# Three of the first seven transfers issued by ScalarE instead of SyncE, in a streaming encoder block on eight cores

### Which function is being tuned?

```python
def reference(x, norm_mix_g, w_in, conv_w, pool_w, pool_scale, w_out,
              norm_mlp_g, w_ff1, w_ff2, norm_final_g):
    for l in range(DEPTH):                      # DEPTH = 1
        xn = rmsnorm(x, norm_mix_g[l])
        proj = jnp.einsum('bsd,de->bse', xn, w_in[l])     # 1024 -> 2048
        h = proj[..., 0:CONV_WIDTH]                       # four parts of 512
        gate_b = proj[..., CONV_WIDTH:2 * CONV_WIDTH]
        gate_c = proj[..., 2 * CONV_WIDTH:3 * CONV_WIDTH]
        v = proj[..., 3 * CONV_WIDTH:]
        y_conv = short_gated_conv(h, gate_b, gate_c, conv_w[l])
        y_pool = multiscale_causal_pool(v, pool_w[l], pool_scale[l])
        y = jnp.concatenate([y_conv, y_pool], axis=-1)
        x = x + jnp.einsum('bse,ed->bsd', y, w_out[l])
        xn = rmsnorm(x, norm_mlp_g[l])
        hid = jnp.square(jax.nn.relu(jnp.einsum('bsd,df->bsf', xn, w_ff1[l])))   # 1024 -> 4096
        x = x + jnp.einsum('bsf,fd->bsd', hid, w_ff2[l])
    return rmsnorm(x, norm_final_g)
```

### Which lines change?

Three transfers are issued at the start of ScalarE's program, ahead of its first wait and its table load: v's block 1, `x_t_rest`, and v's blocks 4 and 5. SyncE issues the head, h's blocks 0 and 1, v's 2 and 3, v's 6 and 7, h's 2 and 3 and then the rest as before. Sources, destinations, sizes and semaphores stay. `load(t)` of SyncE issues transfer t; in this range transfer t is piece t. V_END is 5.

```diff
@@ block.sync
             sp.dma_start(front_and_raw[:, REST:FRONT + WIDE], head_in).then_inc(raw_landed[0], 16)
-            load(1)
             load(2)
-            sp.dma_start(front_and_raw[:, 0:REST], x_t_rest_in).then_inc(x_t_rest_landed, 16)
-            for n in range(3, V_END + 2):
+            load(3)
+            for n in range(V_END, V_END + 2):
                 load(n)
@@ block.scalar
         def _(act):
+            def load_first(t):
+                group = TRANSFERS[t]
+                act.dma_start(raw[:, in_raw(group.start, group.stop)], source(group)).then_inc(raw_landed[t % LANDINGS], 16)
+
+            load_first(1)
+            act.dma_start(front_and_raw[:, 0:REST], x_t_rest_in).then_inc(x_t_rest_landed, 16)
+            load_first(4)
             act.wait_ge(ones_ready, 1)
             nc.scalar.activation(root[:, 2:3], ones[:, 0:1], ACT.Sqrt).then_inc(table_loaded, 1)
```

### Where does the old version spend its time?

The page is one execution under the profiler, slowest core; times in us unless marked ns, Lnnn a source line. Parts: engine busy times, 40 slices in busy tenths (PEclk is TensorE's granted clock), DMA queues, the critical chain, the costliest instruction groups (busy, mean ns, idle before and its releaser), DMA issues.

```text
span 160.5 us, 2604 instructions; the slowest of 8 cores (159.1 to 160.5 us)
## 1 busy us (share of the span) xinstructions
PE 150.6 (94%) x712; PEld 124.3 (77%) x712; DVE 128.0 (80%) x151; ACT 117.8 (73%) x152; POOL 9.7 (6%) x25
## 2 busy tenths in 40 slices
PE   6995999999999999999999999999999999999940
PEld 6964888788878888788888888888888888879830
DVE  0666627778897989999996996989878888987962
ACT  3467609769999929598968959798868768968531
POOL 4371004000000000000000000000000000000030
PEclk9997899999999999999999999999999999999996
DMA  4999999999999999999999999999999999992003
GB/s 132 245 292 317 339 313 339 349 323 343 343 335 331 347 339 355 331 335 341 339 317 323 325 306 343 335 355 319 347 355 347 321 355 347 342 319 75 0 0 131
DMA packets 8333, 47.94 MB, mean 299 GB/s; under 512 B 960, under 2 KB 1216, under 8 KB 3456
## 3 DMA queue, kind: packets, MB, share of 16 engines
q1 hardware_dynamic: 8176, 47.52, 88.7%
q10 hardware_dynamic: 144, 0.26, 0.4%
HBM read 47.25 MB, written 0.52 MB: 298 GB/s over the span
## 4 chain that ended last, share of the span: by engine, by line
PE 65%; DMA 18%; DVE 5%; issue 5%; ACT 3%; SPq 1%; DVEq 0%; ACTq 0%
PE bank L760 50%; DMA raw<-weights 18%; DVE w_lo L510 4%; PE bank L773 4%; PE bank L792 3%; PE bank L795 3%; ACT w_hi L393 3%; PE bank L801 2%; PE bank L829 1%; PE bank L826 1%; PE bank L837 1%; PE bank L857 1%; PE bank L873 1%; SPq L312 1%; PE bank L846 0%
## 5 line engine op out<-in xcount | busy, mean ns | idle before, releaser
L510 DVE TENSOR_TENSOR w_lo<-raw,w_hi 128x1024 fp32r<-128x1024 f32 (+2 forms) x78 | 104.0, 1371 | 17.1 <-ACT w_hi L393 16.1
L393 ACT ACTIVATE w_hi<-raw 128x1024 fp32r<-128x1024 f32 (+2 forms) x78 | 87.4, 1161 | 15.2 <-DMA raw<-weights 12.9
L760 PE MATMUL bank<-w_hi,xt_hi 128*128 128x512 f32 x96 | 30.3, 409 | 1.8 <-ACT w_hi L393 1.8
L760 PE MATMUL bank<-w_lo,xt_hi 128*128 128x512 f32 x96 | 29.5, 399 | 0.1
L760 PE MATMUL bank<-w_hi,xt_lo 128*128 128x512 f32 x96 | 29.0, 396 | 0.0
L760 PE MATMUL bank<-w_lo,left_hi 128*128 128x512 f32 x72 | 22.0, 393 | 0.2 <-DVE w_lo L510 0.2
L760 PEld LDWEIGHTS bank<-w_lo,xt_hi 128*128 128x128 f32 x96 | 18.1, 192 | 5.0 <-issue 1.4
L760 PE MATMUL bank<-w_hi,left_lo 128*128 128x512 f32 x72 | 21.7, 391 | 0.0
L760 PE MATMUL bank<-w_hi,left_hi 128*128 128x512 f32 x72 | 21.6, 390 | 0.0
L760 PEld LDWEIGHTS bank<-w_hi,xt_lo 128*128 128x128 f32 x96 | 18.3, 191 | 4.1
L760 PEld LDWEIGHTS bank<-w_hi,xt_hi 128*128 128x128 f32 x96 | 17.3, 190 | 5.2 <-issue 2.2
(11 more groups left out here) (100 smaller groups left out, 108.0 us busy)
## 6 DMA issues: line engine op xcount, KB each, us to landing
raw<-weights SPq DMA_DIRECT2D x38, 1024.0 KB, 19.3
raw<-weights SPq DMA_DIRECT2D x10, 512.0 KB, 12.8
raw<-weights SPq DMA_DIRECT2D x3, 256.0 KB, 19.4
raw<-head SPq DMA_DIRECT2D x1, 480.0 KB, 4.0
raw<-x_t_rest SPq DMA_DIRECT2D x1, 384.0 KB, 7.6
pool_map_head_sb<-pool_map_head SPq DMA_DIRECT2D x1, 288.0 KB, 17.3
out<-mixer SPq DMA_DIRECT2D x2, 128.0 KB, 2.0
out<-mixer ACTq DMA_DIRECT2D x1, 256.0 KB, 2.2
```

Of the source, the lines that this page charges most:

```text
L393: nc.scalar.activation(w_hi[:, in_split(n)], raw[:, in_raw(n, n + 1)], ACT.Copy).then_inc(w_hi_ready, 1)
L510: nc.vector.tensor_tensor(w_lo[:, in_split(n)], raw[:, in_raw(n, n + 1)], w_hi[:, in_split(n)].bitcast(F32), ALU.subtract).then_inc(w_lo_r ...
L760: done = nc.tensor.matmul(target(p), stationary, moving, start=first and i == 0, stop=last and i == 3 * p.nk - 1)
```

### How fast was the old version?

| | |
|---|---|
| median time, slowest core | 161.66 us |
| the profiled execution's own time | 162.24 us |
| its span, first to last instruction (slowest core) | 160.5 us |
| spans of the eight cores | 159.1 to 160.5 us |
| TensorE (PE) busy | 150.6 us, 94% |
| VectorE (DVE) busy | 128.0 us, 80% |
| ScalarE (ACT) busy | 117.8 us, 73% |
| SyncE's DMA queue (q1) | 47.52 MB, 88.7% of 16 engines |
| ScalarE's DMA queue (q10) | 0.26 MB, 0.4% |
| mean granted TensorE clock, this core | 0.980 |

### Faster or slower?

New time over old: 1.0033, so close to no change.

The changed kernel takes 162.17 us (median of 8 runs, 162.08 to 162.49). Against the runs of the kernel before on the same chip the ratio is 1.0033, with a 95% interval of 1.0022 to 1.0044, which is 0.53 us of 161.7 us. Two of the 8 runs of the kernel before were disturbed (176.7 and 177.1 us) and are left out of that ratio.

A forecast was written before the change was run, and what follows sets the result against it. The prediction took TensorE to set the time, its start fixed by the landing of v's blocks 2 and 3. A 1.5 us later landing less 0.5 us from a fuller pipe gave +1.0 us: 162.7 us, range 160.6 to 164.6.

The forecast's parts named there:

- The saved issue time is worth nothing: At the start, blocks 2 and 3 are issued about 0.8 us earlier but stand behind other transfers; worth next to nothing.
- The order moves, taken at half: At the start, v's blocks 4 and 5 run beside 2 and 3, landing up to 2.9 us late; half taken, 1.5 us.
- 0.5 us back from a fuller pipe: In the start-up transfers, an estimated 0.5 us comes back from a fuller pipe, set against the 1.5 us delay.
- What moves TensorE's start moves the end by about as much: From 13.75 us TensorE hardly waits until the closing chain, so a shift of that moment shifts the end about equally.
- The lower clock: Behind TensorE's 1.8 us wait for blocks 2 and 3 the clock is 1.2 GHz; an earlier landing would remove part.
- The other side, 160.5 us: At the start, two queues fill DMA engines better, the landing comes a microsecond early, giving 160.5 us; chance of faster 0.34.

### Why was the prediction right, and which step of it failed?

The prediction was slower by 1.0 us, at 162.7 us, range 160.6 to 164.6. Measured was 162.17 us, a ratio of 1.0033 (1.0022 to 1.0044), slower by 0.53 us.

**The main cause.** Issued from two engines, the first transfers share the DMA engines pairwise, and v's blocks 2 and 3 (the pair), which TensorE waits for, land together with blocks 4 and 5. On the mean of the cores they landed at 13.48 us instead of 11.97 us, their split started at 13.56 us instead of 12.22 us, and TensorE's first product on them at 14.90 us instead of 13.55 us. In the changed kernel the split follows the landing by 0.08 us and the product follows the start of the split by 1.33 to 1.34 us on each of the eight cores. TensorE stood idle ahead of that product for 0.2 to 1.2 us on seven cores. On the eighth it did not wait, since its earlier products were late as well. Only about 0.5 us of the 1.35 us reaches the measured time, and the traces show why: in its last third the kernel before is held by the weight stream. On five of its eight cores the chain of work that ended last runs through a weight transfer issued at 110 us or later, as at 110.59 us on the slowest; in the changed kernel it does so on none. On another chip, where the kernel before took 165.1 us, two mid-stream transfers were cut down and nothing else was changed, so that stale values stood in for those weights; it took 0.9778 of its time (0.9713 to 0.9843).

**The saved issue time is worth nothing: right.** The transfer of blocks 2 and 3 was issued 0.94 us sooner and landed 2.05 us later on the slowest cores (14.38 against 12.33 us, issue plus time to landing). The Trainium skill, "DMA: Bandwidth & Descriptors", section "Issuing engines are not separate DMA queues", says that starting transfers from several engines saves only the issuing time. The trace agrees: on the mean of the cores the rate from 2 to 4 us was 206 GB/s where the kernel before had 228, from 8 to 12 us it was 318 against 300, and from 2 to 12 us both moved nearly the same, 2.68 against 2.64 MB.

**The order moves, taken at half: right in kind, its size by luck.** The prediction had this landing 1.5 us late, half of the 2.9 us between ScalarE's start on blocks 2 and 3 (12.41 us) and a row at 15.34 us that was read as blocks 4 and 5. That row is blocks 6 and 7. Blocks 4 and 5 had landed at 13.41 us, 1.08 us behind the pair on that core and 1.58 us on the mean of the cores, and half of that is 0.5 to 0.8 us. Measured is a landing 1.51 us later on the mean: the pair came nearly as late as its neighbour used to, and the half was wrong as well. The two errors cancelled. The split started only 1.34 us later, since on seven cores of the kernel before ScalarE was still rounding the transposed input when the pair landed. With all loads on one queue and blocks 4 and 5 issued ahead of 2 and 3, the product started at 15.53 us, against 15.34 us for the changed kernel on the same chip: the late pair alone reproduces the late start. With one queue and the head behind v's block 1 it started at 14.44 us, so the late head is the smaller cause.

**0.5 us back from a fuller pipe: wrong.** The prediction took this off for DMA engines that two queues keep better filled. The 0.03 MB more by 12 us are worth 0.1 us at the rate of that stretch, by estimate, and the first product of the pair is 1.35 us late where its split is 1.34 us late. That the sum still came near the measured time is not this term's merit.

**What moves TensorE's start moves the end by about as much: this step failed.** It was read from a TensorE that is 94% busy and hardly waits after 13.75 us. Between 105 and 150 us it waited only 0.2 us for VectorE on the slowest core, and that is short because the stream is only just too slow, not because it is far ahead. Before, the last 211 matmuls took 41.7 to 43.4 us, by core, and ScalarE stood idle 7.5 us for weights between 105 and 150 us on the slowest core; after, they took 41.5 to 41.6 us on all cores. The start was 1.35 us later, and the last matmul began at 152.98 us on the mean of the cores, against 153.08 us before. On a chip where the last weights landed near 149 us and not near 147 us, the changed kernel with the same late start took 0.9977 of the time before (0.9929 to 1.0026): no loss is told apart there.

**Where the 0.53 us sits.** The two profiled executions cannot show it: that of the kernel before took 162.24 us, 0.6 us over its median, and its slowest core spans 160.5 us as the changed kernel's spans 160.4. What they show is a mechanism. In the changed kernel every core's span is the start of its 91st matmul plus 134.7 to 135.0 us, so the core that starts latest (25.69 us) ends last (160.4 us). In the kernel before that difference ranges from 135.2 to 136.9 us, since the stream adds to it. The stream hides the delay on the cores that start early and not on the latest one, and the metric is the slowest core. This account fits the cores of the profile; the size of 0.53 us was not isolated, since no other chip of this study showed the loss.

**The lower clock: hardly on the path in the changed kernel.** The prediction counted the 1.2 GHz stretch behind TensorE's wait among the things at stake, from the slowest core. The other seven cores of the kernel before had none there. On the slowest it cost 1.3 us: from the first product on the pair to the 91st matmul it took 11.2 us, and 9.9 to 10.0 us on the others. The changed kernel has no such stretch behind that wait. It has one on four cores behind waits of 1.2 to 2.4 us for the head, where the next landing is awaited anyway; on two of the four it left TensorE next to no idle time ahead of the pair (0.0 and 0.2 us), so there the late head alone would have given nearly the same start. With four more warm-up products the clock stayed at 2.4 GHz on all cores, and the first product of the pair still came 1.31 us after its split began; the ratio was 0.9989 (0.9955 to 1.0022). Where the pair is early the stretch does count: with one queue and the head behind v's block 1, the four cores that had it began on the pair 1.6 to 3.6 us behind the split's start, the other four 1.3 to 1.5 us.

**The other side, 160.5 us: it did not come.** This was the case for a faster kernel, and it needed the pair to land a microsecond sooner; it landed 1.51 us later.

### What carries over to other kernels?

Here a second issuing engine changed the order in which transfers landed and hardly how fast they did; put the transfer that the critical engine awaits first ahead of its neighbours, not beside them. Before pricing a start-up delay at full size, look at who waits for whom in the last third: a compute engine at 94% with short waits can stand level with a stream that is itself full, and then both a delay and a gain at the start are partly absorbed. The chain that ended last shows it where it runs through a late landing, and the test is to shorten the stream alone.

### What did the runs show of the hardware beyond what was expected?

From 8 to 12 us of the changed kernel, while both queues had work, the packets went out about one for one (191 of SyncE's queue, 195 of ScalarE's on the slowest core). A transfer issued on a queue that had been idle, with many already issued on the other, was not served at once. These are the KB that ended in each two microseconds, counted from the packets of the slowest core's trace: in the changed kernel, and in the run where ScalarE issued two transfers late, at 4.97 us and 5.41 us.

```
us        changed: SyncE's queue, ScalarE's    issued late: SyncE's, ScalarE's
6 to 8              266   122                            232     0
8 to 10             344   297                            652     0
10 to 12            336   319                            424   141
12 to 14            460   192                            372   285
14 to 16            688     4                            248   326
```

The first data packet of the late transfer started at 10.57 us, 5.6 us after its issue, though its queue held nothing else. The Trainium skill, "DMA: Bandwidth & Descriptors", section "Queues, rings and completion order", has each engine take turns between the queues that have work. The counts from 8 to 12 us of the changed kernel fit that. In the 5.6 us before the late transfer's first packet no turns were taken, and the trace does not show whether the transfer was already work for the engines. How much issued work stands ahead of such a transfer was not measured.

The end of the last weight packet also lay 1.0 us earlier in the changed kernel than before (146.3 against 147.3 us on the mean of the cores), with the same bytes. One profiled execution of each is too little to say why, and no run tested it.
